# Expert weights of a MoE stage reloaded in two parts, and one first load without its wait

## What was changed

The semaphore of each slot becomes two, one for gate/up (two transfers) and one for down (one transfer). A slot's gate/up half is loaded again when the gate/up matmuls of its expert are done (`gu`), its down third when the down matmuls are (`yp`). PE waits for the first ahead of gate/up and for the second ahead of down. In the first round the load of slot 3 no longer waits for the first gather.

```diff
@@ -353,7 +353,8 @@
             "r_exp_in", "r_exp_out", "onehots", "ranks_ps", "counts_ok"))
         srow_ok, tbl_ps, idx_ok, round_done = (sem(n) for n in (
             "slot_rows_ok", "table_ps", "idx_ok", "round_done"))
-        wload = [sem(f"expert_loaded{j}") for j in range(UNROLL)]
+        wgu_ld = [sem(f"expert_gate_up{j}") for j in range(UNROLL)]
+        wdn_ld = [sem(f"expert_down{j}") for j in range(UNROLL)]
         gdma = [sem(f"gathered{j}") for j in range(UNROLL)]
         sdma = [sem(f"scattered{j}") for j in range(UNROLL)]
         cg, cs_, xtp, xte, gu, gcp, gsm, gex, silu2, hh, htp, hte, yp, yev = (sem(n) for n in (
@@ -446,13 +447,16 @@
                     sp.dma_start(wr[:, :, GROUPS:], w_re[l].rearrange("(k p) n -> p k n", p=P)).then_inc(late_ld, 16)
                     sp.dma_start(gffn[:, :], ffn_norm[l].unsqueeze(0).broadcast_to([P, D])).then_inc(late_ld, 16)
 
-                    def load_expert(e, j):
+                    def load_gate_up(e, j):
                         o = EXP_OFF[j]
                         for k, w in enumerate((w_gate, w_up)):
                             sp.dma_start(ring[:, o + 2048 * k:o + 2048 * (k + 1)].rearrange("p (n c) -> p n c", n=2),
-                                         w[l, e].rearrange("(n p j) f -> p n (j f)", n=2, j=4)).then_inc(wload[j], 16)
+                                         w[l, e].rearrange("(n p j) f -> p n (j f)", n=2, j=4)).then_inc(wgu_ld[j], 16)
+
+                    def load_down(e, j):
+                        o = EXP_OFF[j]
                         sp.dma_start(ring[:, o + 4096:o + 6144],
-                                     w_down[l, e].rearrange("(p k) n -> p (k n)", k=2)).then_inc(wload[j], 16)
+                                     w_down[l, e].rearrange("(p k) n -> p (k n)", k=2)).then_inc(wdn_ld[j], 16)
 
                     def turns(rnd):
                         for j in range(UNROLL):
@@ -461,16 +465,30 @@
                                     sp.wait_ge(wo_ps, 4)
                                 if j == 1:
                                     sp.wait_ge(wo_ps, 8)
-                                if j == 3:
-                                    sp.wait_ge(gdma[0], 16)
                             else:
-                                sp.wait_ge(yp, rnd * EXP + j + 1)
-                            load_expert(j, j)
-                        with sp.Fori(1, TURNS) as i:
-                            for j in range(UNROLL):
-
-                                sp.wait_ge(yp, rnd * EXP + i * UNROLL + j + 1)
-                                load_expert(i * UNROLL + j, j)
+                                sp.wait_ge(yp, rnd * EXP + CREDIT)
+                            load_gate_up(j, j)
+                            load_down(j, j)
+
+                        def again(i, j):
+                            sp.wait_ge(gu, rnd * EXP + (i - 1) * UNROLL + j + 1 + CREDIT)
+                            load_gate_up(i * UNROLL + j, j)
+
+                        def down_again(i, j):
+                            sp.wait_ge(yp, rnd * EXP + (i - 1) * UNROLL + j + 1 + CREDIT)
+                            load_down(i * UNROLL + j, j)
+
+                        again(1, 0)
+                        with sp.Fori(1, TURNS - 1) as i:
+                            for j in range(1, UNROLL):
+                                again(i, j)
+                                down_again(i, j - 1)
+                            again(i + 1, 0)
+                            down_again(i, UNROLL - 1)
+                        for j in range(1, UNROLL):
+                            again(TURNS - 1, j)
+                            down_again(TURNS - 1, j - 1)
+                        down_again(TURNS - 1, UNROLL - 1)
 
                     turns(FIRST)
                     sp.wait_ge(counts_ok, 1)
@@ -1131,7 +1149,7 @@
 
                         def gate_up(i, j):
                             v = rnd * EXP + i * UNROLL + j + 1
-                            pe.wait_ge(wload[j], 48 * (rnd * TURNS + i + 1))
+                            pe.wait_ge(wgu_ld[j], 32 * (rnd * TURNS + i + 1))
                             pe.wait_ge(xte, rnd * XPER + i * UNROLL + j + 1 + CREDIT)
                             pe.wait_ge(gsm, v + CREDIT - 2)
                             w = ring[:, EXP_OFF[j]:EXP_OFF[j] + 4096].rearrange("p (z k f) -> p k z f", z=2, k=8)
@@ -1150,7 +1168,8 @@
                                 ins = pe.transpose(bank[4 + j % 2][:, k * P:(k + 1) * P], hv[:, k, :], ident)
                             ins.then_inc(htp, 1)
 
-                        def down(v, j):
+                        def down(i, v, j):
+                            pe.wait_ge(wdn_ld[j], 16 * (rnd * TURNS + i + 1))
                             pe.wait_ge(hte, v + CREDIT)
                             pe.wait_ge(yev, v + CREDIT - 2)
                             w = ring[:, EXP_OFF[j] + 4096:EXP_OFF[j] + 6144].rearrange("p (k n) -> p k n", k=2)
@@ -1170,14 +1189,14 @@
                                     h_T(before, (j - 1) % UNROLL)
                                 x_T(i, j + 1)
                                 if some:
-                                    down(before, (j - 1) % UNROLL)
+                                    down(i if j else i - 1, before, (j - 1) % UNROLL)
 
                         x_T(FIRST, 0)
                         turn(FIRST)
                         with pe.Fori(1, TURNS) as i:
                             turn(i)
                         h_T((rnd + 1) * EXP, UNROLL - 1)
-                        down((rnd + 1) * EXP, UNROLL - 1)
+                        down(TURNS - 1, (rnd + 1) * EXP, UNROLL - 1)
 
                     most = pe.value_load(cmax[0:1, 0:1], min_val=0, max_val=T)
                     slot_table(FIRST)
```

## The program it belongs to

```python
D_MODEL, SEQ, DEPTH = 1024, 512, 2
N_EXPERTS, TOP_K, D_EXPERT = 32, 2, 256

def expert_block(args):           # for each expert e, on the tokens routed to it
    xb, e = args
    return (jax.nn.silu(xb @ w_gate[e]) * (xb @ w_up[e])) @ w_down[e]
```

## Baseline

| | us |
|---|---|
| time, median of 3 (1528.23 to 1531.5) | 1530.87 |
| span of the profiled execution | 1528.6 |
| PE busy in it | 1263.2 (83%) |
| L1140, gate/up matmuls, 1024 of them | 253.7 |
| L1159, down matmuls, 512 of them | 124.0 |
| idle time of PE ahead of L1140 until w_exp_down landed | 83.2 |
| DMA ring<-w_exp_down_dram in the chain that ended last | 10% of the span |

### Its profile

How to read it: one execution, slowest core, us unless ns; L and a number is a source line. 1 busy time by engine, 2 the same in 40 slices (tenths; PEclk the granted TensorE clock), 3 DMA queues, 4 the chain that set the end, 5 groups by cost and what they waited for, 6 DMA issues and landing times. The chain is left out here.

```text
span 1528.6 us, 16584 instructions
## 1 busy us (share of the span) xinstructions
PE 1263.2 (83%) x5340; PEld 700.2 (46%) x5340; DVE 557.6 (36%) x1147; ACT 449.6 (29%) x1080; POOL 379.4 (25%) x484
## 2 busy tenths in 40 slices
PE   5589999998995877888639899999989768778882
PEld 4474444556773322333228544445577633323330
DVE  5236653337613211111164365533383321111113
ACT  3114443343110332223232234433521213222321
POOL 4422000005501323222246220000083023323231
PEclk9799999999995999999859999999999779999997
DMA  6520201103036899999552211101212459999994
GB/s 185 171 57 23 88 1 56 55 0 128 1 142 253 336 409 412 409 403 399 207 218 87 56 58 53 55 1 56 98 31 78 193 194 410 411 411 409 407 386 179
DMA packets 90010, 287.62 MB, mean 188 GB/s; under 512 B 16957, under 2 KB 22164, under 8 KB 80720
## 3 DMA queue, kind: packets, MB, share of 16 engines
q1 hardware_dynamic: 74384, 263.35, 45.4%
q0 software_dynamic: 10880, 16.82, 3.0%
q10 hardware_dynamic: 4672, 6.53, 1.2%
HBM read 280.88 MB, written 24.64 MB: 200 GB/s over the span
## 5 line engine op out<-in xcount | busy, mean ns | idle before, releaser
L1140 PE MATMUL bank<-ring,xeT 128*64 128x512 f32 x1024 | 253.7, 640 | 86.3 <-DMA ring<-w_exp_down_dram 83.2
L901 PE MATMUL bank<-hT,ring 128*128 128x512 f32 x512 | 258.3, 607 | 1.6 <-ACT gate_tanh L571 1.6
L1140 PEld LDWEIGHTS bank<-ring,xeT 128*64 128x64 f32 x1024 | 83.8, 145 | 252.2 <-issue 252.2
L1568 DVE TENSOR_TENSOR gu<-bank,gu_half 64x512 f32<-64x512 f32 x64 | 43.7, 683 | 401.5 <-ACT gu_half L736 401.5
L1640 POOL TENSOR_TENSOR w_oab_lo<-ring,w_oab_hi 128x512 fp32r<-128x512 f32 x32 | 46.3, 1468 | 353.0 <-ACT w_oab_hi L661 353.0
L1159 PE MATMUL bank<-ring,heT 128*64 128x512 f32 x512 | 124.0, 605 | 6.2 <-ACT heT L746 2.3
L736 ACT ACTIVATE gu_half<-bank 64x512 f32<-64x512 f32 x64 | 38.0, 593 | 297.7 <-PE bank L1140 297.7
L901 PEld LDWEIGHTS bank<-hT,ring 128*128 128x128 f32 x512 | 82.4, 191 | 59.8 <-issue 53.8
L1658 POOL DMA_INDIRECT gathered<-h_rows,cur_gather x72 | 75.5, 1049 | 61.6 <-POOL cur_gather L1655 61.6
L1368 DVE TENSOR_REDUCE unit_stats<-bank 128x1 f32<-128x128 f32 (+1 forms) x64 | 31.4, 491 | 156.0 <-PE bank L951 156.0
L1666 POOL DMA_INDIRECT y_rows<-y_expert,cur_scatter x64 | 65.7, 1027 | 56.6 <-POOL cur_scatter L1663 55.8
(11 more groups left out here) (195 smaller groups left out, 2137.8 us busy)
## 6 DMA issues: line engine op xcount, KB each, us to landing
ring<-w_exp_gate_dram SPq DMA_DIRECT2D x64, 1024.0 KB, 10.4
ring<-w_exp_up_dram SPq DMA_DIRECT2D x64, 1024.0 KB, 12.4
ring<-w_exp_down_dram SPq DMA_DIRECT2D x64, 1024.0 KB, 16.9
ring<-w_in_dram SPq DMA_DIRECT2D x12, 2048.0 KB, 7.9
ring<-w_o_dram SPq DMA_DIRECT2D x4, 2048.0 KB, 11.6
y_loaded<-y_rows SPq DMA_DIRECT2D x8, 1024.0 KB, 8.0
ring<-w_oa_dram SPq DMA_DIRECT2D x4, 1024.0 KB, 9.7
ring<-w_ob_dram SPq DMA_DIRECT2D x2, 2048.0 KB, 7.9
```

Of the source, the lines that this page charges most:

```text
L901: ins = pe.matmul(b[:, :], w[:, k, col:col + P], hT[:, k, :], start=k == 0, stop=k == KD - 1)
L1140: ins = pe.matmul(bank[2 + j % 2][n * SLOTS:(n + 1) * SLOTS, :], xeT[:, j % 2, c, n * SLOTS:(n + 1) * SLOTS], w[:, n * 4 + c], start=c == ...
L1568: dve.tensor_tensor(r[0:SLOTS, :], bank[2 + j % 2][0:SLOTS, :], gtmp[0:SLOTS, j % 2, :], ALU.add).then_inc(gsm, 1)
```

## Timing with the edit

The kernel now needs 1.5% less time.

With the change the kernel takes 1507.8 us (median of 4, 1506.5 to 1508.6) against 1531.2 us (median of 4; the 1530.87 given earlier is that of three of them): ratio 0.985, 95% interval 0.983 to 0.986, so 23.4 us less. The profiled execution has a span of 1506.9 us (before: 1528.6).

A forecast was written before the change was run, and what follows sets the result against it. Weight transfers were taken to bound the expert stage, ending with the last landing plus PE's remaining work; 8.0 us at the start and 5.5 at the end, 13.5 a layer, 27 in two, of 1530.9 gave 1504 us, range 1497 to 1514.

The forecast's parts named there:

- DMA sets the pace, and the middle stays as it is: Expert stage: weight transfers at 411 GB/s, DMA share 1.02, set the pace; everything between start and end stays at that rate.
- The stream starts 8.0 us earlier in each layer: Stage start: the 28 reloads start after the first gate/up, 1245.51, instead of the first down matmuls, 1253.51: 8.0 us earlier.
- The early load of the fourth slot makes room for that: Stage start: the fourth slot's load, moved into the routing, makes room for the earlier reloads; alone it only fills idle time.
- Less work behind the last landing, 5.5 us a layer: Stage end: last down starts 1.7 us after the last landing instead of 7.7; 6 us saved, 5.5 allowing for a wait.
- The sum, 27 us: Both layers' expert stages: 8.0 + 5.5 = 13.5 us saved a layer, 27 in two, of 1530.9.
- The ways to a slower end: Expert stage: deeper queues delay gathers and scatters, or smaller steps slow the stream; 7% costs 33 us, 1537; slower 0.02.
- the early fourth load delay the first gather: Stage start: a late first gather, behind the fourth slot's load, would cost a few us per layer at most.

## Afterwards

### Why the prediction was right in the main and 3.8 us too low

The main cause of the outcome, 1507.8 us instead of 1531.2: the stage ends when a stream of expert weights, which DMA moves at about 411 GB/s in both kernels, has landed and PE has done the work behind it, and the two-part reload starts that stream some 8 us earlier in each layer. In the second layer the DMA engines were full for good 7.8 us after the first gate/up began instead of 15.6. With the two-part reload confined to the first of seven turns the kernel took 1509.9 us, 21.8 less than before (by the stages, each from a layer's first gate/up to its last down, 18.5 of the change's 24.9); with it confined to the other six, 1521.7 us, 10.0 less. Both kept PE's separate waits, which alone saved 5.0. The rest comes from the end of the stream, 4.7 us a layer: less work stands behind the last transfer.

- **DMA sets the pace, and the middle stays as it is: right.** From 560 to 600 us the engines moved 411 GB/s at a share of 1.02 in both kernels. PE's idle time ahead of gate/up until weights landed fell from 83.2 to 64.5 us, which is a sign and not the source of the gain.
- **The stream starts 8.0 us earlier in each layer: right.** The first reload went out 5.5 and 5.8 us after the layer's first gate/up began instead of 13.6 and 13.4: 8.1 and 7.6 us. The 0.4 missing in the second layer is the first gate/up itself, 5.61 us instead of 5.13.
- **The early load of the fourth slot makes room for that: wrong.** Alone it changed nothing (1531.7 against 1531.8 us), as forecast. But with the rest of the change in place and this load put back behind the first gather, the kernel took 1507.2 us, no slower than with it; only the stages were 1.6 and 1.7 us longer. The late load keeps the DMA engines full while the reload queues up behind it, and so saves the 2 us that pass in the other kernel between the issue of the reload and full engines.
- **Less work behind the last landing, 5.5 us a layer: right in kind, too large by about 0.8.** From the first reload to the last gate/up it took 4.7 us less in each layer. Some 0.3 of the excess is a slip: the prediction had the last down start 7.7 us behind the last landing before the change and 1.7 with it, a saving of 6, but worked the 1.7 out from 7.44, which counts from the start of the last gate/up, 0.24 later. Two transfers of 2.85 us give 5.7. And the last down matrix landed less than two transfers behind the last gate/up's weights. In the second layer the last two down loads were issued at 1452.5 and 1455.7 and took 20.2 and 20.9 us, so the last landed at 1475.9 or, with the durations the other way round, 1476.6, against 1471.0: 4.9 to 5.6 (first layer: 4.9 to 5.8). And the stream itself, from first reload to last landing, was not shorter but 0.2 to 0.9 us longer (239.5 to 240.2 for 239.2). The last two down loads of the changed kernel (durations of the issues in ns, their starts, times to landing):

```profile
L458 SPq DMA_DIRECT2D ring<-w_exp_down_dram x2: 993/2058/3122, 1452.5 to 1455.7; - x2
...
DMA to landing us min/median/max: 20.2/20.6/20.9
```

  The DMA view by half microseconds shows a more ragged end, first the changed kernel from 1460 to 1480 us, then the kernel before from 1480 to 1500:

```profile
DMA  9999999997998989777664543272211100000001
```

```profile
DMA  9999999999999997444122110000006100000000
```

  The engines run dry over some 8 us (1468 to 1476) instead of 4.5 (1487.5 to 1492). By the Trainium skill, page "DMA: Bandwidth & Descriptors", section "Queues, rings and completion order", one copy is split over the rings of up to 16 DMA engines, each with a ring of its own; engines out of step by the end agree with that. That the longer queue sets them out of step was not tried.
- **The sum, 27 us, against 23.4 measured.** The stages gave 12.7 + 12.2 = 24.9 us in the profile. Of the 2.1 missing there the end term accounts for 1.7, the start for 0.2 net, and the work from the last gate/up on, 0.1 us longer in each layer, for the rest. The further 1.5 lies outside the stages, in a rest that spreads over 5 us in the single profiles of eight kernels without regard to the change, so it can't be put down to it.
- **The ways to a slower end did not occur.** Deeper queues did not slow the stream by 7%: the median from issue to landing rose from 10.4, 12.4 and 16.9 us (gate, up, down) to 18.2, 22.7 and 21.9, at the same GB/s. They did not hold up gathers and scatters either, whose medians were 6.5 and 6.6 us before and 6.6 and 6.6 after:

```profile
gathered<-h_rows,cur_gather POOLq DMA_INDIRECT x72, 6.6
y_rows<-y_expert,cur_scatter POOLq DMA_INDIRECT x64, 6.6
```

  Nor did the early fourth load delay the first gather: from the operation on slot_rows, from which the gather's indices are made, to the first gate/up it took 13.4 and 12.8 us before, 13.3 and 12.8 after.

The separate wait and the two-part reload need each other. The separate waits alone saved 5.0 us; the whole change with PE waiting for all three matrices again saved 8.2; both together 23.4. The two-part order lets the last two down matrices land behind everything else, which is good for a PE that needs only gate/up by then, and bad for one that needs both: it then had two experts to do behind the last landing, 13.7 us, where the kernel before had one, 9.6. The Trainium skill, page "DMA: Bandwidth & Descriptors", section "Rules for kernel authors", advises to issue a DMA early and to wait on its semaphore late; the runs agree, with 5.0 us for the later wait alone and 15.8 for it within the change.

### What to carry to other kernels

When a stream of transfers at full rate sets the pace, look at its two ends: how long the queue is empty before it fills for good, and how much compute stands behind the last landing. Freeing the first buffer sooner and ordering the last transfers by when they are needed was worth 24.9 us of stage here, while the rate in the middle stayed as it was. And before a load is issued earlier, ask what the DMA engines then do in the time that it leaves: here they stood idle, and the early load gained nothing alone and 1.6 to 1.7 us of stage a layer within the change.

### What the hardware showed that was not expected

SyncE's own instruction that issues a load got slow. In the kernel before, each issue of w_down took 346 to 472 ns; in the changed one up to 5024, median 3185 (its L458, 64 issues, minimum/median/maximum):

```profile
L458 SPq DMA_DIRECT2D ring<-w_exp_down_dram x64: 345/3185/5024, 428.3 to 1455.7; - x64
```

```profile
L454 SPq DMA_DIRECT2D ring<-w_exp_down_dram x64: 346/416/472, 425.1 to 1477.0; - x64
```

It came where loads pile up. In the changed kernel an issue at 1236.43, onto a nearly empty queue, still took 0.37 us. In the kernel before, six first loads of the first layer go out in a row from 453.68 us, and none took over 0.47 us to issue. With the fourth slot's early load as the only change it is nine, and the last two took 2.47 and 4.92 us, while the 24 issues of w_down between 500 and 700 us, where reloads go out as before, took 0.43 us at most:

```profile
457.87 2.47 SPq L452 DMA_DIRECT2D ring<-w_exp_up_dram  x1
460.44 4.92 SPq L454 DMA_DIRECT2D ring<-w_exp_down_dram  x1
```

No cost shows here: the transfers were queued some 20 us ahead of their landing, and the engines stayed at a share of 1.02. What it would do to short, urgent transfers on the same queue was not tried.
